# Second mixer of a two-layer decoder step: key projections of all head pairs placed ahead of the first attention turn

### Which function is being tuned?

```python
def diff_attn_prompt(q12, k12, v, lam):          # one block of 128 queries
    s = einsum('bqmhd,bkmhd->bmhqk', qb, k12) * 64 ** -0.5
    s = where(kpos <= qpos, s, -inf)
    p = softmax(s, axis=-1)
    w = p[:, 0] - lam * p[:, 1]
    return einsum('bhqk,bkhd->bqhd', w, v)

def diff_attn_sample(q12, k12_new, v_new, k12_past, v_past, lam):
    p = softmax(concat([q12 . k12_past, q12 . k12_new]) * 64 ** -0.5)
    w = p[:, 0] - lam * p[:, 1]
    return w[..., :P] . v_past + w[..., P:] . v_new
```

### Which lines change?

The eight units of slabs 5 and 6 come before `EARLY`, so the program's list places them ahead of turn 0 and they use four banks in rotation in place of bank 3 alone. Turns 0 to 5 had two units each. Now turns 0 to 3 have one each, before their values step, and turns 4 and 5 have none. The slabs are reloaded after the same units as before; only the indices are rewritten. The pieces are placed anew by the cost model from the changed `items`.

```diff
         U0 = len(units)
         units += feature_units(4, (1, 1), K12) + feature_units(0, (0, 1), Q12)
-        EARLY = len(units)
         units += feature_units(5, (1, 2), K12)
         units += feature_units(6, (0, 2), K12)
-        K_ALL = len(units)
+        EARLY = K_ALL = len(units)
         units += feature_units(1, (1, 3), Q12)
...
-        follows = {U0 + 3: (5, 1), EARLY - 1: (6, 0), EARLY + 3: (1, 1), K_ALL - 1: (2, 0), PAIR1 - 1: (3, 1)}
+        follows = {U0 + 3: (5, 1), U0 + 7: (6, 0), U0 + 11: (1, 1), K_ALL - 1: (2, 0), PAIR1 - 1: (3, 1)}
...
-        late = {n: 2 for n in range(6)}
+        late = {n: 1 for n in range(4)}
         late.update({n: 1 for n in (6, 8, 10, 12, 18, 19, 20, 21)})
```

### Where does the old version spend its time?

One profiled execution on the slowest core, in us unless ns is written; L12 is line 12 of the kernel. 1 busy time (PEld: TensorE's weight loads), 2 busy tenths in 40 slices (PEclk: granted clock), 3 DMA queues, 4 the chain that ended last, 5 costly groups with the idle time before them and its releaser, 6 DMA issues. The chain is left out here.

```text
span 1416.1 us, 22910 instructions
## 1 busy us (share of the span) xinstructions
PE 1171.0 (83%) x9270; PEld 705.1 (50%) x9270; DVE 400.7 (28%) x1039; ACT 266.7 (19%) x699; POOL 56.5 (4%) x76
## 2 busy tenths in 40 slices
PE   7899999879975999927987988788867971999970
PEld 5688888745452333226875765444543430333320
DVE  2133332244430111144011223332333333111117
ACT  2122222030111111142110132122242010111114
POOL 4000000000011000020000000000000002000002
PEclk9999999979987999968999899899869995999995
DMA  9953332188156999975979963999552524699955
GB/s 339 382 177 93 99 98 70 64 306 328 50 218 238 365 423 424 307 251 194 342 282 346 350 214 118 351 367 358 211 203 111 245 119 168 258 412 425 425 206 191
DMA packets 134728, 358.53 MB, mean 253 GB/s; under 512 B 10319, under 2 KB 67840, under 8 KB 123486
## 3 DMA queue, kind: packets, MB, share of 16 engines
q1 hardware_dynamic: 117358, 293.79, 56.7%
q0 software_dynamic: 9344, 34.92, 6.3%
q10 hardware_dynamic: 7920, 28.35, 5.1%
HBM read 309.69 MB, written 47.33 MB: 252 GB/s over the span
## 5 line engine op out<-in xcount | busy, mean ns | idle before, releaser
L1294 PE MATMUL bank<-W,XT 128*32 128x512 f32 x1728 | 195.2, 604 | 2.4 <-DVE XT L1369 2.4
L1294 PEld LDWEIGHTS bank<-W,XT 128*32 128x32 f32 x1728 | 53.9, 111 | 124.2 <-issue 120.6
L1058 PE MATMUL bank<-WOUT,CAT 128*128 128x512 f32 x256 | 111.6, 594 | 0.0
L2028 PE MATMUL bank<-XT,W 128*128 128x260 f32 x448 | 109.8, 400 | 0.7 <-ACT Q L2177 0.4
L471 PE MATMUL bank<-XT,WH 128*128 128x260 f32 x448 | 100.0, 384 | 0.0
L1316 PE MATMUL bank<-WD,GT 128*32 128x512 f32 x864 | 98.2, 595 | 1.5 <-DVE GT L1390 1.5
L2028 PEld LDWEIGHTS bank<-XT,W 128*128 128x128 f32 x448 | 86.2, 198 | 21.7 <-issue 8.0
L471 PEld LDWEIGHTS bank<-XT,WH 128*128 128x128 f32 x448 | 84.6, 190 | 13.3
L471 PE MATMUL bank<-WH,XT 128*128 128x256 f32 x384 | 84.0, 379 | 0.0
L471 PEld LDWEIGHTS bank<-WH,XT 128*128 128x128 f32 x384 | 72.5, 190 | 10.0 <-issue 0.4
L1058 PEld LDWEIGHTS bank<-WOUT,CAT 128*128 128x128 f32 x256 | 48.0, 190 | 57.9 <-issue 57.8
(11 more groups left out here) (390 smaller groups left out, 1286.6 us busy)
## 6 DMA issues: line engine op xcount, KB each, us to landing
W<-in_w13f SPq DMA_DIRECT2D x38, 2048.0 KB, 15.7
PGS<-in_KP SPq DMA_DIRECT2D x128, 384.0 KB, 5.2
PGS<-in_VP SPq DMA_DIRECT2D x128, 384.0 KB, 5.2
WD<-in_w2f SPq DMA_DIRECT2D x38, 1024.0 KB, 16.0
CAT<-XS ACTq DMA_DIRECT2D x27, 512.0 KB, 9.2
WH<-in_w_a SPq DMA_DIRECT2D x13, 1024.0 KB, 11.9
XS<-CAT POOLq DMA_DIRECT2D x20, 512.0 KB, 16.0
WOUT<-in_w_out SPq DMA_DIRECT2D x4, 2048.0 KB, 12.6
```

Of the source, the lines that this page charges most:

```text
L1058: last = nc.tensor.matmul(PB[2 * (i % 2) + c][:, :], CAT[:, k, t * P:(t + 1) * P], w_out(c)[:, k, :], start=(k == 0), stop=(k == KC - 1))
L1294: last = nc.tensor.matmul(PB[2 + g % 2][32 * j:32 * j + 32, :], XGT[:, g % 2, k, 32 * j:32 * j + 32], W13[:, LANES[g][j] % WRING, k, :], s ...
L2028: last = nc.tensor.matmul(PB[u["bank"]][0:u["m"], 0:u["w"]], u["lhsT"](w, k), u["rhs"](w, k), start=(k == 0), stop=(k == KC - 1))
```

### How long did it take before?

| | |
|---|---|
| time, median of three runs | 1420.35 us (1418.7 to 1420.96) |
| the profiled execution's own time | 1417.93 us |
| its span in the profile | 1416.1 us |
| TensorE busy | 1171.0 us, 83% |
| VectorE / ScalarE busy | 400.7 us / 266.7 us |
| granted TensorE clock, mean | 0.909 of full speed |
| DMA, mean | 253 GB/s |
| first scores of the turns | at 770.69 us |
| TensorE waits for V pages, the costliest group | 19.8 us |
| last turn's value products | at 1030.95 us |

### What was predicted before the run?

Page arrival and TensorE together bound 771 to 817 us, then TensorE with its waits; 6 to 8 us of softmax waits saved, less 2 to 4 for K pages, some 6 reaching the end, summed as about 7: 1413.5 us, range 1403 to 1422.

### Faster or slower?

The edit cost 1.0% of the run time.

The changed kernel is slower: 1431.3 us (median of 8 runs, 1425.39 to 1436.96) against 1416.66 us for the kernel before (8 runs, 1411.63 to 1420.96). The ratio is 1.0102, with a 95% interval of 1.0073 to 1.0131, so the loss is about 14 us. The work is the same: 22,910 instructions in both traces.

The account below looks back on a forecast made before the run.

Parts of the forecast that it names:

- the first scores could slip by 42 us at no cost: Eight units of about 3.77 us move ahead of turn 0, so first scores come about 42 us later, near 812 us.
- 6 to 8 us of saved softmax waits: At transposes of turns losing the unit directly before them: of 10.1 us in six waits, 6 to 8 us go.
- an earlier V stream: V pages near 853 instead of 872.57 us; of the 19 us only some 6 us reach the end.
- Units and K pages fit together in 45 us: Until 817 us, ten K pages and eight units need about 45 us, what DMA needs too; K pages finish no later.
- the way to a slower time: Slabs and K pages land late, turns 4 and 5 expose about 5 us softmax latency: about 1425 us; slower 0.18.
- Own-key scores near 820 us, V pages near 853: Own-key scores wait for the last key unit, at 840.71 us; they come near 820, V pages near 853 instead of 872.57.

Follow-up runs that it names:

- half of the change: Against the kernel before: only slab 5's four key units moved ahead of turn 0, slab 6's stay between the turns; 1423.88 us, 1.0029 (1.001 to 1.0047).

### Why was the prediction wrong?

The forecast was 1413.5 us, 7 us faster than the kernel before. The changed kernel took 1431.3 us and is about 14 us slower. The main cause of the 14 us is the place of the first scores. The change put the scores of turn 0 behind all twelve key units, when the K pages, the only other filler, were used up. TensorE then waited 5.17 us for turn 0's softmax (3.72 us before), and the own-key scores and with them the V pages stood behind that wait. With the first scores issued again behind the eighth unit, and all key units still ahead of turn 0's transposes, the kernel took 1422.8 us, 1.0031 of the kernel before (1.0004 to 1.0058), against 1.0102 (1.0073 to 1.0131) with the whole change. By the ratios that one part is worth about 10 of the 14 us. In the profiled runs it is 5.7 of the 10.8 us by which the stretch of changed work (709 to 1031 us in the kernel before) had grown: the stage between the last K page and the first V page fell from 44.7 to 37.0 us, and the V stage, from the first V page to the last V products, gave 3.5 us of that back. That kernel also kept its eight units on one bank in place of four. No unit waits for its bank in either trace, but the two parts were not tried apart.

A second and smaller part goes with K pages. TensorE's waits for them in this stretch rose from 7.1 to 14.2 us. With the K page loads cut to a quarter of their bytes in both kernels the gap fell from 10.8 to 7.8 us in the traces, with 3.5 us more of K page waits still left in the changed one. With that cut and the first scores put back as well it was 0.3 us in the traces, 313.6 against 313.3 us (by the times 0.9961 against 0.9936, intervals that overlap). The traces support this part; the times alone don't settle its size.

The step of the forecast that failed is that the first scores could slip by 42 us at no cost. It put nothing for that in the sum, and counted 6 to 8 us of saved softmax waits and an earlier V stream in its place. The sum was also loose: 6 to 8 less 2 to 4 us is about 4, and some 6 more were to reach the end, which makes 10 and not the 7 us that it gives.

Point by point:

- **Units and K pages fit together in 45 us.** The forecast had the first scores near 812 us, 42 us later, since ten pages and eight units would take "what DMA needs too", and counted 2 to 4 us more of waits. They came at 828.7 us, 54.9 us later counted from the start of the stretch. The sum is of TensorE's work without a wait: the ten pages and eight units took 55.5 us (772.61 to 828.1 us), 7.7 us of them in waits for K pages, where there had been none before. The DMA queue was at its limit in this stretch (DMA share 1.00 before, 0.98 after), and a third slab of weights was now issued ahead of the last K page (at 807.20 us; before, at 815.97 us, behind them all); which of the two made the waits was not tried apart. That packed units and K pages would arrive late was told as the way to a slower time, about 1425 us. Its first half came true. Waits for slabs did not appear, and turns 4 and 5 issued their transposes, without a wait in the timeline, among the V pages.
- **6 to 8 us of softmax waits would go.** They were put down to the unit directly before the transposes. But 3.7 of the 10.1 us were turn 0's own wait, which has no unit directly before it, so only 6.4 us could go at all. Turns 1 to 6 did fall from 6.4 to 2.0 us, yet not as told: turns 1 to 3, which lost that unit, waited 2.0 us where it had been 1.9, and turns 4 to 6, which now run among the V pages, went from 4.5 us to nothing. Against that turn 0's wait grew from 3.7 to 5.2 us, waits in the V stage from 0.8 to 1.3, and waits in the tail, from the end of the V stage to the memory scores, from 0.9 to 5.9 us. Over the whole stretch they rose from 11.8 to 14.3 us. The tail's part is the same in the kernel with the first scores put back (5.8 us), so it is not what separates 1.0102 from 1.0031.
- **Own-key scores near 820 us, V pages near 853.** They came at 840.6 and 868.3 us. The forecast took the last key unit as the only condition. The placement code lets own scores go only behind the item that follows the last key unit, and that item is now the weights step of turn 0, which waits for the softmax.
- **An earlier V stream brings some 6 us to the end.** The forecast had the V pages 19 us sooner and 13 us of turns and unit left over. Counted from the start of the stretch they came 7.4 us sooner, and the tail grew by 17.3 us, with three turns and two units more in it. The V stage took 132 to 136 us in all eight traces, with 108 to 114 us of TensorE work in it. Where the V pages did come 19.7 us sooner (K page loads cut and first scores put back, against the kernel before with the same cut), the tail grew by 18.3 us and the V stage by 1.7, and nothing reached the end, 313.6 against 313.3 us; idle time was 6.3 us less there and busy time for the same work 6.6 us more. What is not done when V pages begin is done after they end. The start does count where the same turns stand ahead of it: with the first scores put back the V pages began 9.1 us sooner than in the changed kernel, behind the same turns, and the stretch was 5.7 us shorter.

### What carries over to other kernels?

Before independent work is gathered ahead of a chain, look at what then stands between the chain's first link and its second. The chain's first instruction should be issued as soon as its own inputs are there, with the gathered work behind it: here that is worth about 10 us by the times and 5.7 us in the traces, with one bank for the gathered units in place of four. The Trainium skill says in "Perfetto Trace Analysis", section Optimization Strategy, that where regimes with different bottlenecks follow one another, interleaving them can help. What the traces show of it is the reverse: with the turns gone from between K pages, and more units in their place, K page waits rose from 7.1 to 14.2 us. And a stage that takes the same time whatever stands in it, as the V stage with its 132 to 136 us, is worth what it overlaps with. Starting it sooner by pushing work behind its start only moves that work to its end.

### What did the runs show of the hardware?

The TensorE clock was granted at half its full speed, that is 1.2 instead of 2.4 GHz, in short stretches throughout, and these move with the order of the work. In the changed kernel one lies over turn 0's wait and what follows it (windows view, columns as above):

```profile
828.00:832.00 4.00, 2.06 (x9) 0.91 (x8) 1.87 (x6) 0.00 (x0) 0.00 (x0) 1.00 0.93 314
832.00:836.00 4.00, 0.15 (x1) 0.15 (x2) 3.23 (x11) 2.15 (x8) 0.00 (x0) 0.51 0.90 296
836.00:840.00 4.00, 4.00 (x8) 1.72 (x8) 0.00 (x0) 0.60 (x1) 0.00 (x0) 0.50 0.98 329
840.00:844.00 4.00, 4.00 (x55) 2.90 (x55) 2.49 (x9) 0.77 (x2) 0.00 (x0) 0.50 0.85 224
844.00:848.00 4.00, 4.00 (x61) 3.11 (x61) 0.00 (x0) 3.17 (x12) 0.00 (x0) 0.79 0.00 1
```

The scores at 836.89 us took 3.77 us, twice the 1.98 us of equal ones at 900.89 us in the same trace. The Trainium skill's "TensorE: Matmul & The Clock Gate", section What's actually happening, says that the array falls to half speed after it has been idle, and this trace agrees: 5.17 us idle, then 0.50. But it isn't a cost of the change as such. The kernel before had the same dip behind turn 0's shorter wait, with 0.50 at 780 to 784 us, and with the first scores put back the dip remained behind a wait of 2.26 us. TensorE's time over the stretch of changed work, with the mean granted clock, shows what the clock may carry. The matmuls are the same in all eight (2,615 or 2,616 of them in each trace):

| kernel | stretch, us | busy | idle | clock |
|---|---|---|---|---|
| before | 322.6 | 275.5 | 47.1 | 0.93 |
| changed | 333.5 | 279.2 | 54.3 | 0.92 |
| changed, own-key scores one item sooner | 333.2 | 283.8 | 49.3 | 0.90 |
| changed, first scores put back | 327.8 | 277.0 | 50.8 | 0.92 |
| half of the change | 335.1 | 278.8 | 56.2 | 0.92 |
| before, K page loads cut | 313.3 | 270.0 | 43.2 | 0.94 |
| changed, K page loads cut | 321.0 | 274.6 | 46.5 | 0.93 |
| first scores put back, K page loads cut | 313.6 | 276.6 | 36.9 | 0.92 |

Busy time for the same work differs by up to 14 us, more than the idle time that some of these edits save. Of the 10.8 us between the first two rows 3.6 us are busy time and go with the lower clock. These are single profiled runs, and no run held the clock fixed, so how much of the 14 us it carries stays open.
